# One SyncE queue, two kinds of transfer: the rotary swaps are issued before the next weight load instead of after it

## The chip, the cores and the metric

The kernel runs on one core of one Trainium2 chip. The metric is the time of one execution on the device in microseconds (us); for the kernel before it is the median of three executions.

## The reference, cut to what matters

One block of a streaming encoder over 4096 tokens of width 1024, in float32. The input is normalised, one projection gives everything else, two attention branches with SiLU gates are merged by sigmoid gates, and an output projection, the residual and a final norm follow.

```python
h = rms_norm(x, norm_g[layer])
proj = jnp.einsum('bsd,de->bse', h, w_in[layer])
(qa, ka, va, za, qb, kb, vb, zb, ga, gb) = jnp.split(proj, split_pts, axis=-1)
qa = partial_rope(qa.reshape(b, s, A_Q_HEADS, HEAD_DIM), pos)    # the first 16 of 64 channels of a head are rotated
ka = partial_rope(ka.reshape(b, s, A_KV_HEADS, HEAD_DIM), pos)
ya = swa_sink_attention(qa, ka, va, a_sinks[layer]) * jax.nn.silu(za)       # 128 keys back
yb = chunked_relpos_attention(qb, kb, vb, b_rel_bias[layer]) * jax.nn.silu(zb)   # 8 chunks back
merged = sigmoid(ga + gate_bias[0]) * (ya @ w_br_a) + sigmoid(gb + gate_bias[1]) * (yb @ w_br_b)
x = x + merged @ w_out
return rms_norm(x, final_g)
```

Only branch A (`qa`, `ka`) has the rotation. It pairs channel i with channel i + 8 of a head.

## The kernel before, in words

The 4096 tokens are worked through in 8 blocks of 512. Within a block every engine walks the same list of steps, `PLAN`, and picks out its own; so the order on each engine's queue is the order of the plan, and the engines meet only at semaphores.

**Weights.** A block uses 58 weight tiles of 128 x 1024 float32 (512 KB), in the order of `TILES`. The first are 0 to 3 (`vt`, the values of branch B), 4 (`k0`), 5 (`q0`), 6 (`v0`), 7 (`k4`), 8 (`q4`), 9 (`z0`), 10 (`q1`), 11 (`z4`), 12 (`k5`), 13 (`q5`); later 15 is `q2`, 18 is `q6`, 20 is `q3` and 23 is `q7`. Each tile is multiplied in four steps `("mm", tile, 0..3)` of six matmuls each (TensorE, PE below), followed by `("job", name, n)`, in which ScalarE (ACT) copies the product out of PSUM. The products are made of three float32r matmuls each, with the weight and the activation split into a high and a low part. So each tile passes three engines before PE uses it:

- SyncE (its queue is SP) loads it into `w_raw`, two buffers taken in turn. `load_w` for tile n + 2 stands at `("mm", n, 0)`, and it waits until both halves of tile n have been split (`w_split`), as it overwrites that buffer.
- ACT makes `w_hi` (L1090) in two halves. Half 0 of tile n + 2 stands at `("mm", n, 3)`, ahead of the job of tile n; half 1 of tile n + 1 stands at `("mm", n, 1)`. It waits for the load and for PE to be done with the same half of the tile two before it.
- GpSimd (POOL) makes `w_lo = w_raw - w_hi` (L770).

**Rotation.** For `k0` and `q0` to `q3` the job copies the product to `pre` (L1132). SP then swaps the paired channels by four small transfers within the on-chip memory, `rot <- pre` (`swap`, L681), POOL multiplies `pre` by the cosines (L813) and `rot` by the sines (L818) and adds them (L820). In a block there are five such swaps; the semaphore that `swap` waits for is the one that the ACT copy to `pre` raises.

**Around the swaps at the start of a block.** After the value tiles the plan has `k0`, `q0`, `v0`, `k4`, `q4` back to back, with no attention between them until `q4`. The job of `v0` copies to `turned` (L1141), and directly behind it, ahead of the first product of `k4`, PE transposes `turned` (`turn_v`, L1051). On ACT the order from `k0` on is: half 1 of tile 5, half 0 of 6, job of `k0`; half 1 of 6, half 0 of 7, job of `q0`; half 1 of 7, half 0 of 8, job of `v0`.

**The order on SP** around the first swaps, before the change, is: load tile 6, store of the previous block's last rows, load tile 7, swap of `k0`, load tile 8, swap of `q0`, load tile 9.

Of the kernel before, what the change touches and what calls it, by code (L numbers as in the profile page):

```python
# [32 lines left out]
PAIRS = 4  # L33
# [13 lines left out]
ORDER = [0, 4, 1, 5, 2, 6, 3, 7]  # L47
# [44 lines left out]
def weight_tiles():  # L92


    names = "k0 q0 v0 k4 q4 z0 q1 z4 k5 q5 z1 q2 z5 k6 q6 z2 q3 z6 k7 q7 z3 z7"
    tiles = [("vt", kk) for kk in range(O_TILES)] + [(t[0], int(t[1])) for t in names.split()]
    for d in range(AHEAD):
        tiles += [("ga", d), ("gb", d)]
    for d in range(KT):
        tiles.append(("br", d))  # L100
        if d + AHEAD < KT:
            tiles += [("ga", d + AHEAD), ("gb", d + AHEAD)]
    return tiles + [("o", e) for e in range(KT)]
# [10 lines left out]
TILES = weight_tiles()  # L114
# [249 lines left out]
def program(nc, x, x_t, w, near, far, sinks, norm_g, final_g, gate_b, rope_tab, eye, out):  # L364
# [5 lines left out]
    def sb(name, shape, dt=FP32):  # L370
        size = int(np.prod(shape[1:])) * (2 if dt == BF16 else 4)
        here = off[0]
        off[0] += (size + 63) // 64 * 64
        return at(name, shape, dt, here)
# [13 lines left out]
    q = [sb(f"q{i}", [P, BLK]) for i in range(2)]  # L388
# [139 lines left out]
    def xt_part(i):  # L528

        return slice(i * (KT // 2), (i + 1) * (KT // 2))  # L530
# [13 lines left out]
    def wait_freed(eng, b, step):  # L544

        bank_, k = WHERE[step]
        eng.wait_ge(acc_free[bank_], b * ON_BANK[bank_] + (k + 1))
# [91 lines left out]
    def blocks(eng, body):  # L639

        body(0, True, False)
        with eng.Fori(1, NBLK - 1) as b:
            body(b, False, False)
        body(NBLK - 1, False, True)

    blk = nc.Block()
    with blk as block:


        @block.sync  # L650
        def _(sp):
            def load_w(b, n):

                if n >= NW:
                    b, n = b + 1, n - NW
                g = b * NW + n
                if not (isinstance(b, int) and g < 2):
                    sp.wait_ge(w_split, 2 * g - 2)
                sp.dma_start(w_raw[n % 2][:, :], w[n]).then_inc(w_in[n % 2], 16)

            def load_x(b, t):
                sp.dma_start(x_in[t % 2][:, :], x[bass.ds(b * BLK + t * P, P), :]).then_inc(x_came[t % 2], 16)

            def load_xt(b, i):
                sp.dma_start(xt[:, xt_part(i), :],
                             x_t[bass.ds(b, 1), :, xt_part(i), :].rearrange("a p k t -> (a p) k t")).then_inc(xt_in[i], 16)

            def load_rows(b, part_):

                c = slice(part_ * (D // ROW_PARTS), (part_ + 1) * (D // ROW_PARTS))  # L670
                sp.dma_start(rows[:, :, c],
                             x[bass.ds(b * BLK, BLK), c].rearrange("(t p) d -> p t d", p=P)).then_inc(rows_in[part_], 16)

            def swap(b, step):


                i = ROPE_NO[("rope_k" if step[1] == "k" else "rope", step[2])] % 2
                wait_freed(sp, b, step)
                for h0 in (0, HD):
                    for to, src in ((h0, h0 + HALF_ROT), (h0 + HALF_ROT, h0)):  # L680
                        sp.dma_start(rot[i][to:to + HALF_ROT, :], pre[i][src:src + HALF_ROT, :]).then_inc(rope_swapped[i], 16)  # L681

            def store(b, t):
                sp.wait_ge(o_done, b * TT + (t + 1))
                sp.dma_start(out[bass.ds(b * BLK + t * P, P), :], rows[:, t, :]).then_inc(out_sent, 16)

            for t in range(TT):
                sp.dma_start(rows[:, t, :], x[t * P:(t + 1) * P, :]).then_inc(first_x_in[t], 16)
            sp.dma_start(g_in[:, :], norm_g).then_inc(norm_in, 16)
            sp.dma_start(ident[:, :], eye).then_inc(ident_in, 16)  # L690
            load_w(0, 0)
            for i in range(2):
                sp.dma_start(xt[:, xt_part(i), :], x_t[0][:, xt_part(i), :]).then_inc(xt_in[i], 16)
            load_w(0, 1)
            for dst, src in ((g_out[:, :], final_g), (bias[:, 0:8, :], near), (far_sb[:, :], far),
                             (sink_sb[:, :], sinks), (gb_raw[:, :], gate_b)):
                sp.dma_start(dst, src).then_inc(consts_in, 16)
            sp.dma_start(cs[:, :, :], rope_tab[0]).then_inc(cs_in, 16)
            sp.wait_ge(zeroed, 6)

            def body(b, first, last):
                for step in PLAN:
                    if step[0] == "mm" and step[2] == 0 and not (last and step[1] + 2 >= NW):
                        load_w(b, step[1] + 2)
                    if step[0] == "mm" and step[2] == 0 and step[1]:
                        name, idx = TILES[step[1] - 1]
                        if name in ("k", "q") and idx < PAIRS:
                            swap(b, ("job", name, idx))
                    if step == ("scores", ORDER[-1], 0) and not last:
                        sp.wait_ge(rope_done, (b + 1) * NROPE)  # L710
                        sp.dma_start(cs[:, :, :], rope_tab[bass.ds(b + 1, 1)].rearrange("a p c t -> (a p) c t")).then_inc(cs_in, 16)
                    elif step[0] == "fetch_x" and not last:
                        t = step[1]
                        if t == 0:
                            sp.wait_ge(y_full, b * (2 * KT) + 2 * KT)
                        elif t >= 2:
                            sp.wait_ge(x_ssq, (b + 1) * TT + (t - 1))
                        load_x(b + 1, t)
                    elif step[0] == "fetch_xt" and not last:
                        load_xt(b + 1, step[1])  # L720
                    elif step[0] == "fetch_rows":
                        if step[1] == 0:
                            sp.wait_ge(y_full, b * (2 * KT) + 2 * KT)
                        load_rows(b, step[1])
                    elif step[0] == "store" and not first:
                        store(b - 1, step[1])

            blocks(sp, body)
            for t in range(TT):
                store(NBLK - 1, t)  # L730
            sp.wait_ge(out_sent, 16 * TT * NBLK)
# [757 lines left out]
```

## Time and profile before

| | |
|---|---|
| median of 3 executions | 3332.08 us (3332.02 to 3332.18) |
| the profiled execution's own time | 3332.08 us |
| its span, first to last instruction | 3330.3 us |
| mean granted TensorE clock | 0.999 of full speed |
| PE busy | 3276.6 us, 98% of the span |
| DVE, ACT, POOL busy | 41%, 42%, 44% |
| moved by DMA | 322.25 MB, mean 97 GB/s |

Busy time of an engine is the time in which it executes; queue and semaphore instructions are not counted. A block takes about 415 us. The trace names a matmul by the line of its call and by what it writes and reads.

### The profile page before, as it was taken

The page shows a single profiled execution, that of the slowest core. Times are in us where ns is not written, and L with a number is a line of the kernel's source. Part 1 is how long each engine was busy: PE and PEld are TensorE (multiplying, and loading weights), DVE is VectorE, ACT ScalarE, POOL GpSimd, SP SyncE. Part 2 cuts the span into 40 slices and gives each one's busy share as a digit, 9 for nine tenths or more (in the row PEclk, how much of TensorE's full clock was granted, in tenths as well). Part 3 has the DMA queues.
Part 4 walks back from the last instruction along what each step waited for, and adds up shares of the span by engine and source line. Part 5 has one row for each costly group of instructions (what it writes and reads, how often), then busy time and mean ns, then how long its engine had stood idle before and what let it go on. Part 6 is the DMA issues. An engine that isn't in the chain of part 4 may idle for free.

```text
span 3330.3 us, 48009 instructions
## 1 busy us (share of the span) xinstructions
PE 3276.6 (98%) x16248; PEld 2489.8 (75%) x16248; DVE 1369.4 (41%) x2936; ACT 1398.3 (42%) x2929; POOL 1459.0 (44%) x1216
## 2 busy tenths in 40 slices
PE   7999999999999999999999999999999999999998
PEld 6767876778777787777877778777787777877776
DVE  4562345513455134551345513455134551345412
ACT  4543344433444334453444434444344443444432
POOL 5434553344533445334453345533445334553244
PEclk9999999999999999999999999999999999999999
DMA  4222531124312243122531225312253112531123
GB/s 161 66 67 87 171 109 54 64 86 168 110 59 62 85 168 108 59 64 83 172 104 59 64 83 173 103 59 64 85 174 99 59 64 89 171 98 59 57 89 114
DMA packets 100218, 322.25 MB, mean 97 GB/s; under 512 B 11248, under 2 KB 27760, under 8 KB 97776
## 3 DMA queue, kind: packets, MB, share of 16 engines
q1 hardware_dynamic: 99952, 318.90, 29.7%
q8 instruction: 144, 2.36, 0.3%
q14 instruction: 122, 1.00, 0.1%
HBM read 299.45 MB, written 16.78 MB: 95 GB/s over the span
## 4 chain that ended last, share of the span: by engine, by line
PE 95%; DVE 2%; ACT 1%; issue 1%; POOL 0%; DMA 0%; SPq 0%; POOLq 0%; ACTq 0%; DVEq 0%
PE acc L947 17%; PE acc L949 16%; PE acc L948 16%; PE ps_o L1042 6%; PE ps_pt L1011 6%; PE sc L991 5%; PE sc L947 4%; PE sc L949 3%; PE sc L948 3%; PE sc L982 2%; PE sc L891 2%; PE sc L890 2%; PE sc L889 2%; PE acc L1051 1%; PE sc L914 1%; PE acc L891 1%
## 5 line engine op out<-in xcount | busy, mean ns | idle before, releaser
L770 POOL TENSOR_TENSOR w_lo<-w_raw,w_hi 128x512 fp32r<-128x512 f32 x928 | 1199.2, 1298 | 1778.3 <-ACT w_hi L1090 1777.7
L947 PE MATMUL acc<-h_hi,w_hi 128*128 128x512 f32 x2432 | 1007.5, 414 | 0.0
L949 PE MATMUL acc<-h_hi,w_lo 128*128 128x512 f32 x2432 | 952.8, 392 | 0.0
L948 PE MATMUL acc<-h_lo,w_hi 128*128 128x512 f32 x2432 | 950.4, 391 | 0.0
L1090 ACT ACTIVATE w_hi<-w_raw 128x512 fp32r<-128x512 f32 x928 | 578.7, 626 | 426.7 <-DMA w_raw<-w 122.3
L947 PEld LDWEIGHTS acc<-h_hi,w_hi 128*128 128x128 f32 x2432 | 456.9, 188 | 146.2 <-issue 69.9
L949 PEld LDWEIGHTS acc<-h_hi,w_lo 128*128 128x128 f32 x2432 | 456.5, 188 | 101.9
L948 PEld LDWEIGHTS acc<-h_lo,w_hi 128*128 128x128 f32 x2432 | 458.5, 189 | 75.8
L1178 ACT ACTIVATE probs_b<-sc,negm 128x640 f32<-128x640 f32 x256 | 203.5, 795 | 372.4 <-DVE negm L1294 371.8
L1185 ACT ACTIVATE probs_t<-ps_pt 128x512 f32<-128x512 f32 (+1 forms) x272 | 150.9, 555 | 288.9 <-PE ps_pt L1011 288.9
L1319 DVE SCALAR_TENSOR_TENSOR part<-th,sc 128x512 f32<-128x512 f32 x64 | 43.9, 686 | 467.7 <-PE sc L949 467.7
L1294 DVE TENSOR_REDUCE negm<-sc 128x1 f32<-128x640 f32 x256 | 211.0, 824 | 8.9
L1341 DVE COPY probs_t<-ps_pt 128x512 f32<-128x512 f32 (+1 forms) x188 | 125.4, 667 | 207.1 <-PE ps_pt L1011 206.0
L947 PE MATMUL sc<-y_hi,w_hi 128*128 128x512 f32 x512 | 201.5, 394 | 6.0 <-DVE y_lo L1388 6.0
L949 PE MATMUL sc<-y_hi,w_lo 128*128 128x512 f32 x512 | 199.4, 390 | 0.0
L948 PE MATMUL sc<-y_lo,w_hi 128*128 128x512 f32 x512 | 199.4, 389 | 0.0
L1011 PE MATMUL ps_pt<-ident,probs_b 128*128 128x128 f32 x1200 | 188.2, 275 | 4.9 <-DVE probs_t L1341 4.9
L1011 PEld LDWEIGHTS ps_pt<-ident,probs_b 128*128 128x128 f32 x1200 | 146.0, 141 | 56.8 <-issue 17.4
L1286 DVE TENSOR_TENSOR sc<-sc,bias 128x256 f32<-128x256 f32 (+2 forms) x512 | 184.6, 360 | 3.0
L1148 ACT ACTIVATE th<-acc,gb_half 128x512 f32<-128x512 f32 x128 | 88.1, 688 | 200.2 <-PE acc L949 200.2
L991 PE MATMUL sc<-k_b,q 64*128 64x320 f32 (+3 forms) x992 | 164.3, 448 | 3.5 <-ACT probs_b L1178 3.4
L1042 PE MATMUL ps_o<-probs_t,v_b 128*64 128x512 f32 (+1 forms) x960 | 164.4, 449 | 1.0 <-DVE probs_t L1341 0.3
(135 smaller groups left out, 3887.5 us busy)
## 6 DMA issues: line engine op xcount, KB each, us to landing
w_raw<-w SPq DMA_DIRECT2D x464, 512.0 KB, 3.5
rows<-x SPq DMA_DIRECT2D x36, 512.0 KB, 7.8
xt<-x_t SPq DMA_DIRECT2D x16, 1024.0 KB, 10.1
out<-rows SPq DMA_DIRECT2D x32, 512.0 KB, 2.8
x_in<-x SPq DMA_DIRECT2D x28, 512.0 KB, 5.4
cs<-rope_tab SPq DMA_DIRECT2D x8, 512.0 KB, 4.3
rot<-pre SPq DMA_DIRECT2D x160, 16.0 KB
bias<-near SPq DMA_DIRECT2D x1, 1024.0 KB, 13.9
```

The source lines that it names most:

```text
L770: pool.tensor_tensor(w_lo[n % 2][:, c], w_raw[n % 2][:, c], w_hi[n % 2][:, c].bitcast(FP32), ALU.subtract).then_inc(w_split, 1)
L947: pe.matmul(dst[:, :], hi, src_hi[:, k, :], start=begin, stop=False)
L948: pe.matmul(dst[:, :], hi, src_lo[:, k, :], start=False, stop=False)
L949: mm = pe.matmul(dst[:, :], lo, src_hi[:, k, :], start=False, stop=end)
L991: mm = pe.matmul(sc[hh][:, c, lo:B_HALF], q[n % 2][rows_, t * P:(t + 1) * P], k_b[rows_, s - PAIRS, t * P + c * B_HALF + lo:t * P + (c + 1 ...
L1011: mm = pe.transpose(ps_pt[:, col + (t - t0) * P:col + (t - t0 + 1) * P], weights_of(s, hh, t)[:, r * P:(r + 1) * P], ident[:, :])
L1042: mm = pe.matmul(ps_o[HD * hh:HD * hh + HD, t0 * P:(t0 + n) * P], val, ring(first, turn)[:, col:col + n * P], start=j == every[0], stop=j ...
L1090: act.activation(w_hi[n % 2][:, c], w_raw[n % 2][:, c], ACT.Copy).then_inc(w_hi_done, 1)
L1178: act.activation(p_, score_tile(s, hh, t), ACT.Exp, bias=negm[:, POS[s] % 2, c:c + 1], accum_out=sums[:, POS[s] % 2, c:c + 1]).then_inc(pr ...
L1185: act.activation(ring(first, turn)[:, 0:n], ps_pt[:, 0:n], ACT.Copy).then_inc(pt_out[0], 1)
L1286: dve.tensor_tensor(dst, dst, tab, ALU.add).then_inc(scores_shaped, 1)
L1294: dve.tensor_reduce(nm, score_tile(s, hh, t), AX.XY, ALU.max, negate=True).then_inc(neg_ready, 1)
```

## The change

The swap of a rotated tile is issued at the tile's own `job` step, instead of at the first product of the tile behind it. The job stands right ahead of that product in the plan, and `load_w` stands at that product: so on SP's queue the swap and the load of the tile three further on change places. The step that loads the sines and cosines (`cs`) becomes an `elif` of the same chain; its own condition is as before.

```diff
                 for step in PLAN:
                     if step[0] == "mm" and step[2] == 0 and not (last and step[1] + 2 >= NW):
                         load_w(b, step[1] + 2)
-                    if step[0] == "mm" and step[2] == 0 and step[1]:
-                        name, idx = TILES[step[1] - 1]
-                        if name in ("k", "q") and idx < PAIRS:
-                            swap(b, ("job", name, idx))
-                    if step == ("scores", ORDER[-1], 0) and not last:
+                    elif step[0] == "job" and step[1] in ("k", "q") and step[2] < PAIRS:
+                        swap(b, step)
+                    elif step == ("scores", ORDER[-1], 0) and not last:
                         sp.wait_ge(rope_done, (b + 1) * NROPE)
```

## Rows read from the trace of the kernel before

**Rows 1.** The page, span and busy time by engine.
```profile
span 3330.3 us, 48009 instructions
PE 3276.6 (98%) x16248; PEld 2489.8 (75%) x16248; DVE 1369.4 (41%) x2936; ACT 1398.3 (42%) x2929; POOL 1459.0 (44%) x1216
```

**Rows 2.** The waits by engine: who waited for whom, us in total, times, longest.
```profile
POOL rot L818 <- DMA rot<-pre: 17.5, 17, 1.5
...
PE ps_pt L861 <- DVE spread L1218: 12.6, 1, 12.6
...
PE acc L1051 <- ACT turned L1141: 5.5, 8, 0.7
```

**Rows 3.** The waits of SP's queue, in the same columns.
```profile
SPq L681 <- ACT pre L1132: 192.4, 40, 8.0
```

**Rows 4.** Timeline of SP's queue, fourth block: start, us, engine, line, count.
```profile
1266.31 0.34 SPq L659 DMA_DIRECT2D w_raw<-w  x1
1269.01 2.69 SPq L681 DMA_DIRECT2D rot<-pre  x4
1271.97 0.34 SPq L659 DMA_DIRECT2D w_raw<-w  x1
1274.37 2.66 SPq L681 DMA_DIRECT2D rot<-pre  x4
```

**Rows 5.** Timeline of SP's queue, first block.
```profile
48.22 2.81 SPq L681 DMA_DIRECT2D rot<-pre  x4
51.07 0.44 SPq L659 DMA_DIRECT2D w_raw<-w  x1
```

**Rows 6.** Issue to landing: all loads; the one issued at 1271.97; the one at 1266.31.
```profile
DMA to landing us min/median/max: 3.3/3.5/11.3
...
DMA to landing us min/median/max: 3.6/3.6/3.6
...
DMA to landing us min/median/max: 4.5/4.5/4.5
```

**Rows 7.** Timeline of ACT, fourth block; in brackets the idle time before and its releaser.
```profile
1266.90 0.63 ACT L1090 ACTIVATE w_hi<-w_raw 128x512 fp32r<-128x512 f32 x1 [2.35 <-DMA w_raw<-w]
...
1271.02 0.63 ACT L1090 ACTIVATE w_hi<-w_raw 128x512 fp32r<-128x512 f32 x1 [1.52 <-PE acc L949]
1273.74 0.60 ACT L1132 ACTIVATE pre<-acc 128x512 f32<-128x512 f32 x1 [2.09 <-PE acc L949]
...
1276.46 0.63 ACT L1090 ACTIVATE w_hi<-w_raw 128x512 fp32r<-128x512 f32 x1 [1.60 <-PE acc L949]
1279.18 0.60 ACT L1141 ACTIVATE turned<-acc 128x512 f32<-128x512 f32 x1 [2.09 <-PE acc L949]
```

**Rows 8.** Timeline of PE, fourth block.
```profile
1279.83 0.66 PE L1051 MATMUL acc<-ident,turned 128*128 128x128 f32 x4 [0.69 <-ACT turned L1141]
```

**Rows 9.** Timeline of POOL, fourth block.
```profile
1273.10 1.29 POOL L818 TENSOR_TENSOR rot<-rot,cs 128x512 f32<-128x512 f32 x1 [1.15 <-DMA rot<-pre]
...
1275.73 1.29 POOL L770 TENSOR_TENSOR w_lo<-w_raw,w_hi 128x512 fp32r<-128x512 f32 x1
```

**Rows 10.** Timeline of SP's queue and of ACT around `q1` and `q2`, fourth block.
```profile
1315.37 2.66 SPq L681 DMA_DIRECT2D rot<-pre  x4
...
1322.47 0.62 ACT L1090 ACTIVATE w_hi<-w_raw 128x512 fp32r<-128x512 f32 x1
...
1362.92 2.66 SPq L681 DMA_DIRECT2D rot<-pre  x4
...
1367.38 0.62 ACT L1090 ACTIVATE w_hi<-w_raw 128x512 fp32r<-128x512 f32 x1
1370.87 0.60 ACT L1143 ACTIVATE th<-acc 128x512 f32<-128x512 f32 x1 [2.87 <-PE acc L949]
```

**Rows 11.** PE by window: length, busy (count), granted clock, DMA share, GB/s.
```profile
16.50:20.50 4.00, 4.00 (x10) 1.00 1.04 399
26.50:30.50 4.00, 4.00 (x19) 1.00 0.58 141
```

## The prediction, made before the changed kernel was run

> **What bounds the kernel now.** I read the busy shares first. PE is busy for 98% of the span [rows 1], so the time is PE's own work plus 3330.3 - 3276.6 = 53.7 us in which it has nothing to do. A change of order on a DMA queue removes no PE work; it can only move those gaps. Then the list of waits. PE's largest wait is the single one at the start of the kernel, 12.6 us; the second is 8 waits of 0.7 us each, one in every block, where its transposes wait for ACT's copy to `turned` [rows 2]. That second row is what to look at for this change: in every block there is a place where PE is held by ACT with no slack at all, so whatever delays ACT just ahead of that copy delays PE by as much. Then SP's own waits: all 40 swaps (five in each of eight blocks) waited for the copy to `pre`, none for anything else [rows 3]. Last come the timelines of SP, ACT, POOL and PE over `k0`, `q0` and `v0` of one block [rows 4, 7 to 9], and of the swaps further on [rows 10].
>
> **What the swaps gain.** Nothing. In the fourth block the copies to `pre` for `q0` run from 1273.74 to 1274.34 [rows 7] and the swap is issued at 1274.37 [rows 4], 0.03 us behind. The load ahead of it on the queue had been gone for 2 us. With all 40 swaps released by `pre` [rows 3], no swap now waits behind a load, and to put it first makes none earlier. POOL waits 17.5 us in all for swapped data [rows 2], but no row of PE's waits names POOL's rotation, so even all of that is hidden.
>
> **What the loads lose.** A load now waits in the queue behind a swap, and that is two things: the wait for the job's copy to `pre`, and the four issues, 2.66 to 2.69 us a swap [rows 4]. Behind the waiting swap on SP stands the load of the tile three further on; behind the missing load stands ACT, which has the high half of that tile (L1090) in its queue ahead of the next job. Step by step in the fourth block:
>
> 1. Load of tile 7: now issued at 1266.31. After the change it stands behind the swap of `k0`, which runs from 1269.01 to 1271.70 [rows 4]. The first block shows a load that follows a swap directly: 51.07 against 48.22 + 2.81 = 51.03, so 0.04 us behind [rows 5]. The load goes out at 1271.74, 5.4 us later.
> 2. Landing. The loads take 3.3 us at least and 3.5 in the median; the one that is issued right behind this swap now takes 3.6, and one that has a store just ahead of it 4.5 [rows 6]. I take 3.6, the nearest, and keep 3.3 and 4.5 as bounds. Tile 7 lands at 1275.34.
> 3. ACT now starts half 0 of tile 7 at 1271.02 [rows 7]. It would start at 1275.34, end at 1275.97, and only then copy `q0` to `pre`: 1275.97 instead of 1273.74, 2.23 us late. The 2.09 us in which ACT now idles ahead of that copy are used up.
> 4. The swap of `q0` follows 0.03 us behind the end of the copy: 1276.60 to 1279.26. The load of tile 8, now at 1271.97 [rows 4], goes out at 1279.30 and lands at 1282.90.
> 5. ACT now starts half 0 of tile 8 at 1276.46. It would run from 1282.90 to 1283.53, and the copy to `turned`, now at 1279.18 with 2.09 us of idle time ahead of it [rows 7], starts at 1283.53: 4.35 us late.
> 6. PE's transposes start 0.65 us after that copy starts (1279.83 against 1279.18 [rows 7, 8]), so at 1284.18. PE's wait grows from 0.69 us to about 5.0. PE has nothing to do in that time, as it takes its queue in order.
>
> That a late load holds ACT is already in the trace: at 1266.90 it had idled 2.35 us for one [rows 7]. The eight waits of 0.7 us [rows 2] say that every block comes to this place in the same way, the first too, which has no stores. So the sum is 8 x 4.35 = 34.8 us.
>
> **The rest, at nothing.** POOL: the low half of tile 7 runs now at 1275.73 [rows 9], because POOL has the rotation ahead of it; the high half would be there at 1275.97, so it loses 0.2 us, and PE wants that tile only after the transposes. The rotation of `q0` needs swapped data at about 1279.26 + 1.40 (the time from the end of the first swap, 1271.70, to POOL's start at 1273.10 [rows 4, 9]) and then two operations of 1.29 us: ready at 1283.3, before `k4` even starts on PE. If that cover were gone it would cost the difference, which is below zero here. Load of tile 9 follows the load of tile 8 directly and has the whole of `k4` to land in. `q1`: the swap ends at 1318.03, the load that follows lands at about 1321.7, and ACT wants it at 1322.47 [rows 10]: hidden with 0.8 us left. `q2`: the swap ends at 1365.58, landing at 1369.2, wanted at 1367.38; ACT is 1.8 us late, but it idles 2.87 us before its next operation [rows 10]: hidden; uncovered it would be 1.8 us x 8 = 14. `q3`: in the trace ACT leaves more than for `q1`. The `cs` load is on no changed path. The first block, with shorter attention, may show a fraction of this once; I add nothing.
>
> The profiled execution took 3332.08 us, its span and 1.8 us around it, and that is also the median of the runs, so the sum goes on either: 3332.1 + 34.8 = 3366.9.
>
> The landing has a price in the Trainium skill too, in "DMA: Bandwidth & Descriptors", section "Anatomy of one DMA — SWDGE (gpsimd) path": about 2.0 us fixed plus the bytes over 436 GB/s, an estimate of 3.2 us for 512 KB. By it each of the two landings would be 0.4 us shorter and the sum 8 x 3.55 = 28 us, 3360 us; the trace's 3.6 us for the same transfer goes before it.
>
> **Bounds of the likeliest case.** With 3.3 us for both landings each stall is 0.6 us shorter: 8 x 3.75 = 30, 3362 us. With 4.5 us for both it is 1.8 us longer: 8 x 6.15 = 49, 3381 us. The second load could be slowed since the load of tile 9 now follows it at once; that is in the upper bound.
>
> **Rivals.**
>
> *The clock falls in the new gaps.* In steady work PE has no wait as long as 5 us. At the kernel's start, after the wait of 12.6 us [rows 2], it starts 10 matmuls in 4 us where it later starts 19 [rows 11]: 0.4 us for 512 columns is the pace of 1.2 GHz, the later one that of 2.4 GHz, although the granted clock reads 1.00 in both. Such a stretch loses 9 matmuls of 0.21 us, 1.9 us. If every block's gap brought one on, the time would be 34.8 + 15 us longer, 3382; if some do, in between, say 3374. For it speaks that the gap is far longer than those in steady work; against it, that 5 us is far shorter than 12.6, and no row lies between. The Trainium skill ("TensorE: Matmul & The Clock Gate", part 1, on the clock gate) has the array fall to half clock after an idle stretch and return after sustained work; by that rule, the start of this trace agrees.
>
> *Only one link holds.* If the load of tile 7 were not late for ACT, `pre` of `q0` would be on time, and only the load of tile 8 would be late: out at 1274.37 + 2.66 + 0.04 = 1277.07, landed at 1280.67, `turned` at 1281.30, 2.12 us late: 17 us, 3349. Against it stands step 3, whose landing would have to be 2.2 us shorter than any load's.
>
> *Not slower.* The cover on ACT would have to hold: `turned` stays on time if tile 8 has landed by 1278.55, so if the load is out by 1274.95, 0.6 us after the swap begins; likewise tile 7 by 1269.51, 0.5 us after its swap. That is so if four swap issues cost under 0.5 us when no load is just ahead of them, instead of 2.7. Then the time is 3332. Against it: the swap at 1315.37 [rows 10] is issued several microseconds behind any load and still takes 2.66. A gain beyond 0.2% (6.7 us) would need PE waits that the rows don't have. It also covers the case that the swap isn't moved in fact; but the job step of each rotated tile is in the plan directly ahead of the next product.
>
> **How the numbers follow.** The likeliest case, clock holds: 0.53, 3367 us, its own range 3360 to 3381. Clock falls in some or all blocks: 0.33, 3368 to 3384. One link: 0.07, 3349. Not slower: 0.07, of it 0.04 same and 0.03 faster. Slower by over 0.2% is then 0.93; 0.2% is about what a measurement of this kernel tells from no change. The range 3358 to 3384 leaves out the last two cases and little else.
>
> **What would show it.** In the changed profile: the wait of PE L1051 for ACT `turned` grows from 5.5 us in 8 times to about 40, 8 times; ACT's wait for loads (`w_hi` for DMA `w_raw`) gains 16 waits of some 5 to 6 us; SP issues the load of tile 7 and 8 directly behind the four swap issues; PE's busy time is the same to 0.2% if the clock holds, and its first matmuls after the gap start 0.43 us apart if it falls. It is wrong if PE's wait is much below 4 us a block (the landings or the issues are quicker than their rows), if ACT isn't held at tile 7, or if PE makes up for the gap later, for which I see no waits to take it from.

## The result, and the profile after

The changed kernel takes 3384.28 us in the median (3381.95 to 3385.15, 4 runs) against 3332.13 us (4 runs): a ratio of 1.0153, 95% interval 1.0136 to 1.0172. It is slower by 52 us. The change removed two lines, so L1049 is what L1051 was, L1088 was L1090, L1130 was L1132 and L1139 was L1141.

The profile's page of the changed kernel, span and busy time:

```profile
span 3381.6 us, 48009 instructions
...
PE 3293.6 (97%) x16248; PEld 2503.0 (74%) x16248; DVE 1370.7 (41%) x2936; ACT 1397.2 (41%) x2929; POOL 1458.6 (43%) x1216
```

Against [rows 1] the span is 51.3 us longer. PE's idle time, span less busy, went from 53.7 to 88.0 us, 34.3 more; and PE's busy time, for the same 16248 matmuls, rose by 17.0. These are two different losses, and the busy times tell them apart: a longer wait shows as idle time, slower work as busy time.

The waits of the changed kernel:

```profile
PE acc L1049 <- ACT turned L1139: 40.2, 8, 5.2
PE ps_pt L859 <- DVE spread L1216: 12.7, 1, 12.7
PE sc L945 <- DVE y_lo L1386: 6.0, 8, 0.8
...
ACT w_hi L1088 <- DMA w_raw<-w: 235.5, 65, 7.0
```

The first row answers to the last of [rows 2]: the same 8 waits, 5.5 us before, 40.2 now, 34.7 more. No other wait of PE moved by as much as a microsecond. So the idle part of the loss is one wait in each block. ACT's waits for loads went from 41 to 65 and from 122.3 to 235.5 us.

Where that wait comes from, in the fourth block of the changed kernel. First SP's queue, then ACT, POOL and PE:

```profile
1289.69 2.68 SPq L681 DMA_DIRECT2D rot<-pre  x4
1292.51 0.35 SPq L659 DMA_DIRECT2D w_raw<-w  x1
1297.18 2.67 SPq L681 DMA_DIRECT2D rot<-pre  x4
1299.98 7.23 SPq L659 DMA_DIRECT2D w_raw<-w  x3
```

```profile
1289.06 0.60 ACT L1130 ACTIVATE pre<-acc 128x512 f32<-128x512 f32 x1 [1.42 <-PE acc L947]
1289.56 0.62 ACT L1088 ACTIVATE w_hi<-w_raw 128x512 fp32r<-128x512 f32 x1
1296.03 0.63 ACT L1088 ACTIVATE w_hi<-w_raw 128x512 fp32r<-128x512 f32 x1 [5.85 <-DMA w_raw<-w]
1296.57 0.58 ACT L1130 ACTIVATE pre<-acc 128x512 f32<-128x512 f32 x1
1297.05 0.62 ACT L1088 ACTIVATE w_hi<-w_raw 128x512 fp32r<-128x512 f32 x1
1303.64 0.63 ACT L1088 ACTIVATE w_hi<-w_raw 128x512 fp32r<-128x512 f32 x1 [5.97 <-DMA w_raw<-w]
1304.17 0.58 ACT L1139 ACTIVATE turned<-acc 128x512 f32<-128x512 f32 x1
```

```profile
1301.25 1.26 POOL L816 TENSOR_TENSOR rot<-rot,cs 128x512 f32<-128x512 f32 x1 [0.73 <-DMA rot<-pre]
1302.59 1.26 POOL L818 TENSOR_TENSOR q<-q,rot 128x512 f32<-128x512 f32 x1
```

```profile
1304.81 1.00 PE L1049 MATMUL acc<-ident,turned 128*128 128x128 f32 x4 [4.98 <-ACT turned L1139]
1305.46 0.77 PE L945 MATMUL acc<-h_hi,w_hi 128*128 128x512 f32 x1
1306.04 0.63 PE L946 MATMUL acc<-h_lo,w_hi 128*128 128x512 f32 x1
1306.46 0.63 PE L947 MATMUL acc<-h_hi,w_lo 128*128 128x512 f32 x1
1306.89 0.63 PE L945 MATMUL acc<-h_hi,w_hi 128*128 128x512 f32 x1
```

Both loads now stand directly behind a swap, 0.1 us after its last issue. ACT idles 5.85 and 5.97 us for them, where [rows 7] had 1.5 to 1.6 us of waiting for PE. The idle time that ACT had ahead of `pre` and `turned` is gone from the brackets: both copies start directly behind the late split. POOL has the rotation done at 1303.85, before PE goes on at 1304.81: it is no part of the loss. PE's bracket is 4.98 us instead of 0.69 [rows 8].

The second loss is in PE's last three rows: the matmuls start 0.42 and 0.43 us apart. The changed kernel by window, PE only (length, busy, in brackets the matmuls that run in it, granted clock, DMA share, GB/s):

```profile
1306.00:1308.00 2.00, 2.00 (x6) 0.50 0.14 16
1310.00:1312.00 2.00, 2.00 (x11) 1.00 0.01 2
```

The granted clock is at 0.50 of full speed, its level of 1.2 GHz, right after the gap: 6 matmuls run in 2 us instead of 11, and from one start to the next it is 0.43 us instead of 0.23. By such windows around the eight gaps, the clock went down to 0.50 in all eight blocks and was back 3 to 6 us after PE had gone on. In the kernel before, the same places read 1.00 throughout in all eight.

### The profile page after: what moved, and what is told of

It is laid out like the page before. It is cut to its first block, busy times and chain, and to the rows that moved or that the text cites. A ratio compares the mean times of both kernels' runs of the same rounds, so it can differ in the third digit from the quotient of the medians.

```text
span 3381.6 us, 48009 instructions
## 1 busy us (share of the span) xinstructions
PE 3293.6 (97%) x16248; PEld 2503.0 (74%) x16248; DVE 1370.7 (41%) x2936; ACT 1397.2 (41%) x2929; POOL 1458.6 (43%) x1216
## 4 chain that ended last, share of the span: by engine, by line
PE 91%; DVE 2%; DMA 2%; ACT 1%; issue 1%; SPq 1%; POOL 1%; ACTq 0%; POOLq 0%; DVEq 0%
PE acc L945 16%; PE acc L947 15%; PE acc L946 15%; PE ps_o L1040 6%; PE ps_pt L1009 6%; PE sc L989 4%; PE sc L945 4%; PE sc L947 3%; PE sc L946 3%; PE sc L980 2%; DMA w_raw<-w 2%; PE sc L889 2%; PE sc L887 2%; PE sc L888 2%; PE acc L1049 1%
## 5 line engine op out<-in xcount | busy, mean ns | idle before, releaser
L1088 ACT ACTIVATE w_hi<-w_raw 128x512 fp32r<-128x512 f32 x928 | 578.7, 626 | 529.2 <-DMA w_raw<-w 235.5
```

The source lines that it names most:

```text
L1088: act.activation(w_hi[n % 2][:, c], w_raw[n % 2][:, c], ACT.Copy).then_inc(w_hi_done, 1)
```

## The experiments

In the first four kernels, built on the one before, the rows' line numbers are 3 higher (L1054 is `turned` on PE). In the two built on the changed one they are as above, but that ACT's copy to `turned` is L1143 in e5_busy_gap; in e7_before_turn_late they are those of the kernel before. The first four ran on one chip and share 19 runs of the kernel before (3333.24 us), the other three share 21 (3333.59 us).

**Which swaps.** `EARLY_SWAPS` names the tiles whose swap goes ahead of the load; the others stay as before.

```diff
+EARLY_SWAPS = (("k", 0), ("q", 0))     # run e1_lead_only
+EARLY_SWAPS = (("q", 1), ("q", 2), ("q", 3))     # run e2_fill_only
...
-                        if name in ("k", "q") and idx < PAIRS:
+                        if name in ("k", "q") and idx < PAIRS and (name, idx) not in EARLY_SWAPS:
                             swap(b, ("job", name, idx))
+                    if step[0] == "job" and step[1:] in EARLY_SWAPS:
+                        swap(b, step)
```

> Only the swaps of k0 and q0 go ahead of their load; q1, q2 and q3 stay as before. Theory (the loads of tiles 7 and 8 hold ACT, ACT's copy to turned holds PE, and PE's clock falls in the gap, in every block): all of the loss, 3384 us as the changed kernel, PE's wait for turned about 40 us in 8 waits. Rival (the later swaps bring part of it): clearly under 3384, by what run e2_fill_only is above 3332.

Measured: 3384.32 us, ratio 1.0154 (1.0138 to 1.0171), the same as the changed kernel, as expected; PE's wait:

```profile
PE acc L1054 <- ACT turned L1144: 41.1, 8, 5.4
```

> The other part alone: only the swaps of q1, q2 and q3 go ahead of their load. Theory: their loads are late for ACT by 2 us at most and ACT has idle time there, so 3332 us, at most 3334. Rival: a part of the 52 us is here, 3337 or more.

Measured: 3333.31 us, ratio 1.0001 (0.9991 to 1.0010). In its own rows the load behind the swap of `q2` is late for ACT:

```profile
1371.21 0.63 ACT L1093 ACTIVATE w_hi<-w_raw 128x512 fp32r<-128x512 f32 x1 [2.08 <-DMA w_raw<-w]
1372.52 0.60 ACT L1146 ACTIVATE th<-acc 128x512 f32<-128x512 f32 x1 [0.67 <-PE acc L952]
```

The idle time ahead of the next copy shrank from 2.87 us [rows 10] to 0.67, and PE's wait for `turned` stays at 5.5 us. So the whole loss sits in the swaps of `k0` and `q0`. The same edit of the queue costs 52 us at two of five places and nothing measurable at three. At `q1` the load still comes before ACT wants it; at `q2` it is late, and ACT's idle time takes that up.

**Which of the two.** The same edit with `EARLY_SWAPS = (("q", 0),)` and with `EARLY_SWAPS = (("k", 0),)`.

> Only the swap of q0 goes ahead of its load, so the load of tile 7 is on time and the load of tile 8 waits for a punctual copy and four issues. Theory, stall: the copy to turned is 2.1 us late, PE's wait 2.8 us a block, 22 us in 8 waits, +17 us. Clock: if a gap of 2.8 us leaves it at its upper level, 3349 us; if it falls there as in gaps of 5 us, another 16, 3365 us. Rival (it is the swap of k0 that does the harm): 3332.

Measured: 3357.57 us, ratio 1.0071 (1.0054 to 1.0088). PE's wait, and in its fifth block PE after the gap:

```profile
PE acc L1054 <- ACT turned L1144: 22.3, 8, 2.9
```

```profile
1709.27 0.66 PE L1054 MATMUL acc<-ident,turned 128*128 128x128 f32 x4 [2.82 <-ACT turned L1144]
...
1710.00 0.40 PE L951 MATMUL acc<-h_lo,w_hi 128*128 128x512 f32 x1
1710.23 0.40 PE L952 MATMUL acc<-h_hi,w_lo 128*128 128x512 f32 x1
...
1711.25 0.63 PE L952 MATMUL acc<-h_hi,w_lo 128*128 128x512 f32 x1
1711.67 0.63 PE L950 MATMUL acc<-h_hi,w_hi 128*128 128x512 f32 x1
```

The stall came as expected, 22.3 - 5.5 = 16.8 us more, so this is the "one link" of the prediction by itself. Of the clock neither expectation was met: the time lies halfway. The profile shows why: with gaps of 2.7 to 2.9 us the clock fell in five of the eight blocks (the first, third, fifth, seventh and eighth) and stayed at 1.00 in three. The span is 3355.2, 24.9 us over that of before; less 16.8 of stall, 8.1 are left, 1.6 us for each fall. PE's busy time says the same: 3284.7 us against 3276.6.

> Only the swap of k0 goes ahead of its load. Theory: the load of tile 7 is late and the copy of q0 to pre with it, by 2.2 us, but the load of tile 8 goes out right behind the load of tile 7 and lands before ACT would make the copy to turned late: 3332 us, PE's wait for turned stays at 0.7 us. So the two parts are not additive: 0 and 17 us alone, 35 together, before the clock. Rival (any late load holds PE): 3345 or more.

Measured: 3333.36 us, ratio 1.0001 (0.9992 to 1.0011). Its rows show the late load and where the lateness ends:

```profile
1277.22 0.63 ACT L1093 ACTIVATE w_hi<-w_raw 128x512 fp32r<-128x512 f32 x1 [6.02 <-DMA w_raw<-w]
1277.75 0.58 ACT L1135 ACTIVATE pre<-acc 128x512 f32<-128x512 f32 x1
1278.23 1.14 ACT L1093 ACTIVATE w_hi<-w_raw 128x512 fp32r<-128x512 f32 x2
1280.88 0.60 ACT L1144 ACTIVATE turned<-acc 128x512 f32<-128x512 f32 x1 [1.50 <-PE acc L952]
```

ACT idles 6.02 us for the load of tile 7, as in the changed kernel, but the load of tile 8 went out directly behind it, both splits run back to back, and ACT again waits for PE, 1.50 us, ahead of `turned`. The two parts give 0 and 24 us alone and 51 together (ratios 1.0001, 1.0071 and 1.0154): the swap of `k0` costs only through the swap of `q0`, whose start it delays.

**The clock or the stall.** The changed kernel with PE kept at work in the gap. These matmuls are extra work, their products are not used, and the bank they write is started afresh by `k4`:

```diff
                     elif kind == "turn_v":
+                        claim(b, ("job", "k", 4))
+                        for i in range(18):
+                            pe.matmul(bank(("job", "k", 4))[:, :], h_hi[:, i % KT, 0:P], h_hi[:, i % KT, :],
+                                      start=True, stop=True)
                         claim_with(b, step, ("job", "v", step[1]))
```

> The changed kernel, with 18 matmuls of 512 columns put on PE ahead of the transposes of turned. They write the bank that k4 then starts afresh, so nothing they compute is used. They take 18 x 0.227 = 4.1 us of the gap of 5.0. Theory (the stall costs 35 us and the fallen clock 17 more): PE waits only about 1 us, the granted clock stays at 1.00, and the time is 3384 - 17 = 3367 us, as the copy to turned is as late as before. Rival (the slow pace behind the gap is a matter of the late loads or of SBUF, not of the idle PE): 3384 and the same clock as in the changed kernel.

Measured: 3373.16 us (3369.82 to 3374.86), ratio 1.0122 (1.0107 to 1.0137). The profiled execution took 3369.82 us:

```profile
1292.87 4.24 PE L1066 MATMUL acc<-h_hi 128*128 128x512 f32 x18
1298.02 0.66 PE L1049 MATMUL acc<-ident,turned 128*128 128x128 f32 x4 [0.91 <-ACT turned L1143]
1298.43 0.48 PE L945 MATMUL acc<-h_hi,w_hi 128*128 128x512 f32 x1
1298.75 0.40 PE L946 MATMUL acc<-h_lo,w_hi 128*128 128x512 f32 x1
1298.98 0.40 PE L947 MATMUL acc<-h_hi,w_lo 128*128 128x512 f32 x1
```

The profile's page and waits of this run:

```profile
PE 3310.4 (98%) x16392; PEld 2516.7 (75%) x16392; DVE 1367.7 (41%) x2936; ACT 1396.9 (41%) x2929; POOL 1465.3 (44%) x1216
...
PE acc L1049 <- ACT turned L1143: 7.9, 8, 1.5
```

Behind the gap the matmuls start 0.23 us apart, and in all eight blocks the windows around it read 1.00. The transposes are as late as in the changed kernel: 5.0 us after the end of the last useful matmul. So the idle time of PE made the clock fall, and not the late loads, which are all still there. 144 matmuls whose products nobody uses made the kernel faster: 10 us by the ratios (1.0153 to 1.0122), 13.6 by the profiled spans (3381.6 to 3368.0). The intervals of the two ratios just touch, but the slowest run here (3374.86 us) is 7 us below the fastest of the changed kernel. It is less than the 17 expected, and the clock isn't what is missing. Without the 8 x 4.24 = 33.9 us of the extra matmuls PE's busy time is 3276.5 us, against 3276.6 in the kernel before: all of the clock's part came back. What is missing is idle time. PE's waits ahead of the value tiles (L912) are 5.6 us in this run and 3.6 in that of the changed kernel, 2 us of the 3.4; where they come from isn't shown, and neither is why the median lies 3.3 us above the profiled execution.

**Is `turned` the only place where PE is held?** The changed kernel, and then the kernel before, with the transposes behind the third quarter of `k4`:

```diff
-             [*v[0], ("rope_in", 0)], v[1], [("rope", 0), *v[2]], v[3], [("turn_v", 0), *k4[0]], *k4[1:], *tile("q", 4)]
+             [*v[0], ("rope_in", 0)], v[1], [("rope", 0), *v[2]], v[3], *k4[:3], [("turn_v", 0), *k4[3]], *tile("q", 4)]
```

> The changed kernel, with PE's transposes of turned moved behind the first three quarters of k4 instead of ahead of it. PE has 18 matmuls, 4.1 us, to do while ACT is late. Theory: PE's wait for turned falls from 5.0 us a block to about 0.9, the clock holds, and with it goes nearly all of the loss: 3334 us (3327 of the kernel before without its waits, and 8 x 0.9). Rival (the late loads hold PE in another place too, its own weights): 3350 or more.

Measured: 3336.31 us (10 runs), ratio 1.0009 (0.9999 to 1.0018). The loads and ACT are as late as in the changed kernel; PE hardly is any more:

```profile
PE acc L1049 <- ACT turned L1139: 8.8, 8, 1.4
...
ACT w_hi L1088 <- DMA w_raw<-w: 235.8, 66, 7.7
```

PE's busy time is 3277.4 us, without the 17 us of slower work. The time is 2.3 us over the 3334 expected; 1.6 of these are in the wait for `turned`, 8.8 us where 7.2 were expected. The rival's 3350 is excluded: the late loads hold PE in no other place that costs a measurable time.

> The kernel before, with PE's transposes of turned moved behind the first three quarters of k4. Theory: the eight waits of 0.7 us that the kernel before still has there go away, 5.5 us: 3326.6 us, faster than both kernels. Rival: DVE's copy to v_a is now close ahead of q4, which takes the same bank, and PE waits there instead: 3332.

Measured: 3326.03 us (3324.69 to 3326.60, 11 runs), ratio 0.9977 (0.9968 to 0.9986). The row of waits of PE for `turned` is gone, and nothing took its place:

```profile
1280.46 0.60 PE L1051 MATMUL acc<-ident,turned 128*128 128x128 f32 x4
1280.82 0.48 PE L947 MATMUL acc<-h_hi,w_hi 128*128 128x512 f32 x1
```

This is faster than both kernels: 7.6 us in the medians, of which 5.5 us are the eight waits; PE's busy time is 1.9 us lower too (3274.7). With the transposes there, the change costs about 10 us (3336.3 against 3326.0) instead of 52; 8.8 of these are the waits that are left.

## Why the prediction was right or wrong, point by point

**The swaps gain nothing: right.** No row of PE shows a gain, and POOL had the rotation done ahead of PE either way.

**The load of tile 7: right.** Predicted 3.6 us to land and `pre` of `q0` 2.23 us late. It landed after 3.4 us (the load of tile 8 after 3.6). The price that the prediction quotes beside this from the Trainium skill ("DMA: Bandwidth & Descriptors", section "Anatomy of one DMA — SWDGE (gpsimd) path", an estimate of 3.2 us) is for transfers that GpSimd issues; SyncE issues these, and they took 0.2 and 0.4 us longer. The copies for `k0` and `q0` start 7.51 us apart, against 5.36 before, so 2.15 us late.

**The load of tile 8 and `turned`: right.** Predicted 4.35 us late; PE's bracket grew by 4.29 in this block, and by 34.7 us over the eight against the 34.8 of the sum. Every link was a duration from the nearest row of the same stretch, and that is why the sum is close. That it is as close as 0.1 us is also luck: the loads went out 0.13 to 0.14 us behind the swap where 0.04 was forecast, tile 7 landed 0.2 us sooner, and the two offset each other.

**The rest, at nothing: right.** Run e2_fill_only measures the three later swaps at 1.0001, and its rows show the lateness on ACT at `q2`, 2.1 us where 1.8 was forecast, covered. The 14 us of the case without cover were not needed. Among its signs the prediction named 16 new waits of ACT for loads and left these out: there are 24 (41 to 65). Run e1_lead_only has the 16 of tiles 7 and 8 (57 in all, 97.5 us more), e2_fill_only the other 8 (49, 19.0 us more).

**"One link" as a rival:** its arithmetic is confirmed by e3_q0_only (16.8 us of stall against 17); its condition, that tile 7 isn't late, does not hold in the changed kernel.

**A misread row.** The prediction calls the eight waits for `turned` PE's second largest. They are the third, and the sum doesn't depend on it. The trace of the kernel before has:

```profile
PE sc L947 <- DVE y_lo L1388: 6.0, 8, 0.8
...
PE sc L914 <- DVE h_lo L1231: 2.4, 1, 2.4
...
PE sc L914 <- POOL w_lo L770: 1.5, 1, 1.5
```

**That the clock holds: wrong.** This is the step that failed. The likeliest case added nothing for it and gave 3367 us. The clock fell in all eight gaps and cost 51.3 - 34.7 = 16.6 us, 2.1 us each; the rival had 1.9 each, 3382 us, and 0.33 of the chance. The median of 3384.3 us is at the very end of the stated range, 0.3 us beyond it. The argument against the rival was that 5 us is far shorter than 12.6 us. That is no argument: a wait behind which the pace was low bounds the matter from one side only. It wasn't even the nearest such wait, as PE waited another 2.4 us, until 16.1, right ahead of the slow stretch of [rows 11]. On the other side stood the wait of 1.5 us above, at 25.5, behind which PE kept its full pace [rows 11]. Between these the rows said nothing, and a gap over three times as long as the longest known to be harmless should have been given at least even odds. What the Trainium skill says in "TensorE: Matmul & The Clock Gate", part 1, that an idle array drops to half clock and comes back after sustained activity, is what the trace of the changed kernel then shows, at 0.50 after each gap and at 1.00 again 3 to 6 us after PE had gone on.

## What to carry to other kernels

A queue that issues transfers in order is a place where a cheap, late thing can stand ahead of an early one: before two issues change places, ask which of them waits longer for its semaphore, and put that one last. What such a swap costs is read from the idle time in front of the next operations of the engine that waits for the load: here 2.1 us ahead of `pre` and 2.1 us ahead of `turned`, under loads that came 4.3 and 6.5 us late, while 2.9 us were enough at `q2` under a load 2.1 us late, and the edit was free. And a new gap on TensorE is to be priced with its clock: here each microsecond of new stall cost another half on top (16.6 us on 34.7, 8.1 on 16.8), and moving an independent piece of work into the gap took away the clock's part and all but 8.8 us of the wait.

## What the runs showed of the hardware that was not expected

- Gaps of 2.7 to 2.9 us, in otherwise dense work, already let the granted clock fall in five of eight blocks; gaps of 5.0 us did in eight of eight; gaps of 0.6 to 1.5 us, in e5_busy_gap and e6_after_turn_late, in none of sixteen. The length alone doesn't decide it: in e3_q0_only the clock fell at a gap of 2.67 us and not at two of 2.83. In its fifth block the matmuls behind the gap still started 0.23 us apart (1710.00 and 1710.23) before the pace went to 0.42 or 0.43: the fall can come after PE has gone on.
- At the start of the kernel less was enough. PE waits there for POOL's `w_lo` at 25.6 us; in e4_k0_only (1.8 us) and e6_after_turn_late (2.2 us) the granted clock went to 0.50 once behind that wait, in the seven other profiles (0.9 to 1.7 us) it didn't.
- One issue of a 16 KB transfer within the on-chip memory takes SP 0.62 us in the median, about twice the 0.33 us of a 512 KB load, and the four of a swap hold the queue for 2.66 us in the median, eight times as long as the load. Both are the same before and after the change.
